# Expert layers of a decoder step: retrieval and gates in one pass with the U blocks, then one 512-column pass over V

## The chip, the core and the metric

The kernel runs on one core of a Trainium2 chip. The metric is the device time of one execution in microseconds (us). A core has five engines with instruction streams of their own, which wait for one another by semaphores: PE (TensorE, matrix products into PSUM), DVE (VectorE), ACT (ScalarE), POOL (GpSimd) and SP (SyncE, which here issues nearly all DMA transfers). PE's clock is granted at one of two levels, 2.4 GHz (1.00 in the profile) or 1.2 GHz (0.50).

## What is computed

One inference step of a two-layer decoder for 512 prompt tokens and 8 samples, 520 tokens of width 1024 in all. Layer 0 is a recurrent and attention mixer, layer 1 a convolution module; each is followed by an expert layer and a LayerNorm. The change touches the two expert layers alone:

```
def peer_ffn(x, w_q, sub_keys, u_tab, v_tab):      # cut
    q = (xb @ w_q).reshape(blk, PEER_HEADS, 2, PEER_HALF)
    s = jnp.einsum('thpd,phkd->thpk', q, sub_keys)
    sv, si = lax.top_k(s, PEER_TOPK)
    cand = sv[:, :, 0, :, None] + sv[:, :, 1, None, :]
    cand_idx = si[:, :, 0, :, None] * N_KEYS + si[:, :, 1, None, :]
    top_s, top_pos = lax.top_k(cand..., PEER_TOPK)
    idx = jnp.take_along_axis(cand_idx..., top_pos, axis=-1)
    g = jax.nn.softmax(top_s, axis=-1)
    act = jax.nn.gelu(jnp.einsum('thkd,td->thk', u_tab[idx], xb))
    return jnp.einsum('thk,thkd->td', g * act, v_tab[idx])
```

There are 16384 experts, 8 heads, and 16 picks per head, so a token has 128 of them.

## The kernel before

The kernel gathers nothing per token. It computes the hidden value of every expert for every token and multiplies it by a gate, which is zero for experts that were not picked. Experts come in 128 blocks of 128. A **U block** is 48 products of 128x128 weights with 260 token columns: 8 slices of the model width, two halves of the 520 tokens, and three products each, because every operand is split into a high part and the remainder (uh and ul, xh and xl, in a rounded fp32 type) and three of the four cross products are summed. ACT makes the high part (L1516), DVE the remainder (L1380). A **V block** is the same count of products with roles changed.

Each expert layer is three stages, one after the other, with a barrier between:

- `peer_retrieve`: 16 steps. PE projects the queries of half a head (48 products, L1227 to L1229) and multiplies them with the keys (five score products); DVE searches the top 16 of each token, and splits the next slab of the projection matrix.
- `peer_gates`: five tiles of 104 tokens. DVE picks the best 16 of the pairs of a tile. Then for eight tokens at a time it makes two one-hot matrices per token, `onej` (L1388) and `onei` times weight (L1389), whose product on PE (L1486) is the gate of all 16384 experts for that token. ACT copies it from PSUM into the tile's gate buffer `g` (L1528). PE runs one U block beside each such batch, so 20 of them in a tile, 108 in this stage; gelu (L1523) gives the hidden values. SP stores those after each block (L1568), and the gate buffer in eight stores of 832 KB, one behind each of the first eight blocks of the next tile (L1574). A tile's first copy of gates waits until all eight stores of the tile before have landed.
- `peer_experts`: 32 groups of four V blocks. Hidden values and gates come back from memory, DVE multiplies them (L1819), and splits the product (L1823, L1825). ACT and DVE split V (L1760, L1814). PE does the products of a group for eight slices of the output into two pairs of PSUM banks (L1733 to L1735), and DVE adds each slice to the sum `r` in SBUF (L1832). The first five groups run beside the last 20 U blocks.

Order on each engine is the order in which the code is written; no scheduler changes it. In the loop of batches ACT does uh, gelu, and then the two copies of gates; DVE does ul, and then the one-hots, up to a batch ahead of PE, into two buffers. SP is one queue of DMA issues, so what stands behind a wait there waits too. A U or V block is loaded into a ring of two buffers, and a slot is free again when the block in it is split.

Of the kernel before, what the change touches and what calls it, by code (L numbers as in the profile page):

```python
# [20 lines left out]
F32 = mybir.dt.float32  # L21
# [7 lines left out]
P = 128  # L29
# [5 lines left out]
TT, NT = 104, 5  # L35
# [20 lines left out]
GB = 4  # L56
NG = NK // GB
SELECT, PER_TILE = 8, 20
EXTRA = SELECT
AHEAD = PER_TILE * NT + EXTRA  # L60
FRESH = (NK - AHEAD) // GB

# [1090 lines left out]
class Split:  # L1153


    def __init__(self, s):
        self.xh = s.sb("xh", [P, KC, T], F32R)
        self.xl = s.sb("xl", [P, KC, T], F32R)
        self.u = s.sb("u", [P, 2, KC, P])
        self.uh = s.sb("uh", [P, 2, KC, P], F32R)  # L1160
        self.ul = s.sb("ul", [P, 2, KC, P], F32R)

    def product(self, pe, k, bank, b):

        for h in range(2):
            o = k.ps[:, bank + h, 0:TH]
            t = slice(h * TH, (h + 1) * TH)
            for c in range(KC):
                pe.matmul(o, self.ul[:, b, c], self.xh[:, c, t], start=(c == 0), stop=False)  # L1169
                pe.matmul(o, self.uh[:, b, c], self.xl[:, c, t], start=False, stop=False)  # L1170
                mm = pe.matmul(o, self.uh[:, b, c], self.xh[:, c, t], start=False, stop=(c == KC - 1))  # L1171
        return mm


def peer_retrieve(nc, k, a, layer, sp_x, values, ranks):

    with Stage(nc, f"retrieve{layer}") as s:
        w = a["peer_wq"][layer]  # L1180
        slab = k.ring
        slab_h = s.sb("slab_h", [P, 2, KC, P], F32R)
        slab_l = s.sb("slab_l", [P, 2, KC, P], F32R)
        q = s.sb("q", [P, 2, T])
        keys = s.sb("keys", [P, HP, NK])
        rest = s.sb("rest", [TT, NT, NK])
        top = s.sb("top", [TT, NT, TOPK])
        topi = s.sb("topi", [TT, NT, TOPK], U32)
        landed = [s.sem(f"landed{b}") for b in range(2)]
        keys_landed = s.sem("keys_landed")  # L1190
        fetched = s.sem("fetched")
        slab_high = s.sem("slab_high")
        slab_split = s.sem("slab_split")
        summed = s.sem("summed")
        x_high = s.sem("x_high")
        q_copied = s.sem("q_copied")
        score_free = s.sem("score_free")
        score_ready = s.sem("score_ready")
        link = s.sem("link")
        x_split = s.sem("x_split")  # L1200
        score = [k.ps[0:TT, 4 + 2 * b:6 + 2 * b, :].rearrange("t a n -> t (a n)")[:, 0:NT * NK]
                 .rearrange("t (n m) -> t n m", m=NK) for b in range(2)]
        with s.block() as block:
            @block.sync
            def _(sp):
                for b in range(2):
                    sp.sem_inc(landed[b], 16)
                sp.dma_start(keys[:], a["peer_keys"][layer]).then_inc(keys_landed, 16)
                load_ahead(sp, [(sp_x.u[:, b], a["peer_u"][layer * NK + b]) for b in range(2)], fetched)
                with sp.Fori(0, HP // 2 - 1) as i:  # L1210
                    for b in range(2):
                        wait(sp, slab_split, 2 * i + b + 1)
                        sp.dma_start(slab[:, b], w[bass.ds(2 * i + 2 + b, 1)].rearrange("o p k m -> (o p) k m")
                                     ).then_inc(landed[b], 16)

            @block.tensor
            def _(pe):
                def project(i, b):
                    pe.wait_ge(slab_split, 2 * i + b + 1)
                    pe.wait_ge(q_copied, 2 * i + b + 1)  # L1220
                    for h in range(2):
                        o = k.ps[:, 2 * b + h, 0:TH]
                        t = slice(h * TH, (h + 1) * TH)
                        for c in range(KC):
                            if isinstance(i, int) and i == 0 and b == 0 and h == 0:
                                pe.wait_ge(x_split, c + 1)
                            pe.matmul(o, slab_l[:, b, c], sp_x.xh[:, c, t], start=(c == 0), stop=False)  # L1227
                            pe.matmul(o, slab_h[:, b, c], sp_x.xl[:, c, t], start=False, stop=False)
                            mm = pe.matmul(o, slab_h[:, b, c], sp_x.xh[:, c, t], start=False, stop=(c == KC - 1))  # L1229
                    mm.then_inc(summed, 1)  # L1230

                def scores(i, b):
                    n = 2 * i + b
                    pe.wait_ge(q_copied, n + 3)
                    pe.wait_ge(score_free, n + 1)
                    for t in range(NT):
# [7 lines left out]
                with pe.Fori(0, HP // 2 - 1) as i:  # L1244
                    project(i, 1)
                    scores(i, 0)
                    project(i + 1, 0)
                    scores(i, 1)
# [359 lines left out]

# [508 lines left out]
```

## Time and profile before

| | us |
|---|---|
| runs (three), median | 4715.54 |
| lowest and highest run | 4713.71, 4717.1 |
| span of the profiled execution | 4713.5 |
| PE busy | 4391.2, 93% of the span |
| DVE busy | 2862.9, 61% |
| ACT busy | 1151.9, 24% |
| mean granted clock of PE | 0.946 |

The profiled execution is timed from its first to its last instruction; 4713.5 us stand for it here. Below, a row of the timeline gives start, duration, engine, line, operation, what is written and read, shape and count, and in brackets how long the engine had stood idle before, and what ended that. A duration goes from start to the end of the result, so products in a stream, which overlap, are better read by the distance of their starts. A row of the windows gives a stretch, its length, then for PE, weight loads, DVE, ACT and POOL the busy time with the count of instructions, then PE's clock, the share of the DMA engines and GB/s.

### The profile page before, as it was taken

Reading aid. Unit: us, or ns where it says so; the run is one execution under the profiler, and the core shown is the slowest. Engines: PE = TensorE matmul, PEld = TensorE weight load, DVE = VectorE, ACT = ScalarE, POOL = GpSimd, SP = SyncE. Lnnn points to the kernel's source line nnn. Section 1 sums busy time; section 2 is a strip of 40 time slices with the busy share of each in tenths; the row PEclk is TensorE's granted clock in tenths of the full one; section 3 lists DMA queues with packets and bytes.
Section 4 is the critical chain, followed back from the end, with each engine's and each line's share of the span. In section 5 each row is a group of like instructions: output and inputs, shape, how many; then the busy total and the mean of one; then the engine's idle time right before and its main releaser. Section 6 shows DMA issues by size and latency. Waiting matters only on the chain. (4 is left out here: it accounts for less than half of the span.)

```text
span 4713.5 us, 91695 instructions
## 1 busy us (share of the span) xinstructions
PE 4391.2 (93%) x33800; PEld 4208.7 (89%) x33800; DVE 2862.9 (61%) x6816; ACT 1151.9 (24%) x1581; POOL 5.3 (0%) x11
## 2 busy tenths in 40 slices
PE   8677997889999999999999896889999999999998
PEld 8656676889999999999998846889999999999997
DVE  3641104877766734677776474977776634677775
ACT  2100003123333321211111344133333322111111
POOL 0000000000000000000000000000000000000000
PEclk9876768999999999999999998999999999999999
DMA  3012421135544563455552201135544463555552
GB/s 109 14 65 99 169 90 68 61 93 176 169 140 149 167 215 108 160 186 180 185 180 100 74 16 67 49 105 177 172 157 146 149 218 103 172 187 188 180 185 81
DMA packets 256621, 625.63 MB, mean 133 GB/s; under 512 B 22401, under 2 KB 104450, under 8 KB 255874
## 3 DMA queue, kind: packets, MB, share of 16 engines
q1 hardware_dynamic: 247298, 603.21, 38.8%
q10 hardware_dynamic: 9216, 20.98, 1.2%
q8 instruction: 69, 1.13, 0.1%
q14 instruction: 38, 0.31, 0.0%
HBM read 492.05 MB, written 131.93 MB: 132 GB/s over the span
## 5 line engine op out<-in xcount | busy, mean ns | idle before, releaser
L1169 PE MATMUL ps<-peer_xh,peer_ul 128*128 128x260 f32 x4096 | 1171.2, 286 | 49.4 <-DVE peer_ul L1380 32.5
L1170 PE MATMUL ps<-peer_xl,peer_uh 128*128 128x260 f32 x4096 | 1159.5, 283 | 0.0
L1171 PE MATMUL ps<-peer_xh,peer_uh 128*128 128x260 f32 x4096 | 1158.4, 283 | 0.0
L1169 PEld LDWEIGHTS ps<-peer_xh,peer_ul 128*128 128x128 f32 x4096 | 775.2, 189 | 50.2 <-DVE peer_ul L1380 32.9
L1170 PEld LDWEIGHTS ps<-peer_xl,peer_uh 128*128 128x128 f32 x4096 | 775.5, 189 | 0.0
L1171 PEld LDWEIGHTS ps<-peer_xh,peer_uh 128*128 128x128 f32 x4096 | 775.0, 189 | 0.0
L1735 PE MATMUL ps<-experts_gh,experts_vh 128*128 128x260 f32 x2304 | 650.7, 282 | 0.0
L1734 PE MATMUL ps<-experts_gl,experts_vh 128*128 128x260 f32 x2304 | 649.7, 282 | 0.0
L1733 PE MATMUL ps<-experts_gh,experts_vl 128*128 128x260 f32 x2304 | 649.2, 282 | 0.0
L1832 DVE TENSOR_TENSOR peer_out_r<-peer_out_r,ps 128x520 f32<-128x520 f32 x512 | 354.6, 693 | 432.5 <-PE ps L1735 432.5
L1380 DVE TENSOR_TENSOR peer_ul<-peer_u,peer_uh 128x1024 fp32r<-128x1024 f32 x220 | 269.2, 1224 | 453.6 <-ACT peer_uh L1516 450.1
L1733 PE MATMUL ps<-experts_gh,peer_xl 128*128 128x260 f32 x1792 | 507.1, 283 | 0.0
L1734 PE MATMUL ps<-experts_gl,peer_xh 128*128 128x260 f32 x1792 | 506.8, 283 | 0.0
L1735 PE MATMUL ps<-experts_gh,peer_xh 128*128 128x260 f32 x1792 | 506.6, 283 | 0.0
L1516 ACT ACTIVATE peer_uh<-peer_u 128x1024 fp32r<-128x1024 f32 x220 | 232.6, 1058 | 958.0 <-PE ps L1171 927.2
L1735 PEld LDWEIGHTS ps<-experts_gh,experts_vh 128*128 128x128 f32 x2304 | 434.4, 189 | 0.0
L1734 PEld LDWEIGHTS ps<-experts_gl,experts_vh 128*128 128x128 f32 x2304 | 433.3, 188 | 0.0
L1733 PEld LDWEIGHTS ps<-experts_gh,experts_vl 128*128 128x128 f32 x2304 | 433.3, 188 | 0.0
L1389 DVE TENSOR_SCALAR gates_onei<-iota,gates_cols 128x128 f32<-128x128 f32 x1040 | 352.9, 339 | 0.0
L1733 PEld LDWEIGHTS ps<-experts_gh,peer_xl 128*128 128x128 f32 x1792 | 338.1, 189 | 0.0
L1735 PEld LDWEIGHTS ps<-experts_gh,peer_xh 128*128 128x128 f32 x1792 | 337.6, 188 | 0.0
L1734 PEld LDWEIGHTS ps<-experts_gl,peer_xh 128*128 128x128 f32 x1792 | 337.0, 188 | 0.0
(325 smaller groups left out, 6914.4 us busy)
## 6 DMA issues: line engine op xcount, KB each, us to landing
peer_u<-peer_u SPq DMA_DIRECT2D x256, 512.0 KB, 3.9
experts_v<-peer_v SPq DMA_DIRECT2D x256, 512.0 KB, 3.3
gates<-gates_g SPq DMA_DIRECT2D x80, 832.0 KB, 5.8
experts_g<-gates SPq DMA_DIRECT2D x64, 1040.0 KB, 7.2
hidden<-gates_hid SPq DMA_DIRECT2D x216, 260.0 KB, 4.1
experts_act<-hidden SPq DMA_DIRECT2D x216, 260.0 KB, 3.5
pa_ct<-cache ACTq DMA_DIRECT2D x64, 320.0 KB, 7.8
pa_ct<-cache SPq DMA_DIRECT2D x64, 320.0 KB, 8.2
```

The source lines that it names most:

```text
L1169: pe.matmul(o, self.ul[:, b, c], self.xh[:, c, t], start=(c == 0), stop=False)
L1170: pe.matmul(o, self.uh[:, b, c], self.xl[:, c, t], start=False, stop=False)
L1171: mm = pe.matmul(o, self.uh[:, b, c], self.xh[:, c, t], start=False, stop=(c == KC - 1))
L1380: v.tensor_tensor(sp_x.ul[:, b % 2], sp_x.u[:, b % 2], sp_x.uh[:, b % 2].bitcast(F32), ALU.subtract).then_inc(u_split, 1)
L1389: ins = v.tensor_scalar(onei[:, b % 2, n], k.iota[:], cols[:, 0, tok], cols[:, 2, tok], ALU.is_equal, ALU.mult)
L1516: act.activation(sp_x.uh[:, b % 2], sp_x.u[:, b % 2], ACT.Copy).then_inc(u_high, 1)
L1733: pe.matmul(o, vl[:, b, f], gh[:, par, b, t], start=(b == 0), stop=False)
L1734: pe.matmul(o, vh[:, b, f], gl[:, par, b, t], start=False, stop=False)
L1735: mm = pe.matmul(o, vh[:, b, f], gh[:, par, b, t], start=False, stop=(b == GB - 1))
L1832: v.tensor_tensor(rc, rc, k.ps[:, 4 + 2 * (c % 2):6 + 2 * (c % 2), 0:TH], ALU.add).then_inc(y_free, 1)
```

## The change

One function, `peer_experts`, takes the place of the three stages of each expert layer.

- **U blocks beside everything.** A step of the retrieval is now projection n+1, scores n, and U block n. Tiles have 128 tokens. The tile of the samples is picked first, then prompt tile 0, beside 16 plain U blocks; for four prompt tiles there are 4 plain U blocks and 16 batches of eight tokens, each followed by a U block; another 16 U blocks come last. Splits run three blocks ahead of PE in four slots (`uh`, `ul`), loads five ahead through a ring of two that U and V share.
- **One-hots in three instructions** for a batch of eight tokens: two compares of 128x1024 (L1857, L1858) and a multiplication by the weight (L1861), where there were 16 instructions of 128x128.
- **Gates in pieces** of 32 tokens, in two buffers. A piece is stored in four stores of 512 KB (L1351), one behind each of the next four batches; ACT's first copy into a buffer (L1626) waits until all four stores of the piece before in the same buffer have landed.
- **One V pass.** The 512 prompt columns of all 128 V blocks go into eight PSUM accumulators of one bank each, 24 products of 512 columns for a block. DVE adds nothing on the way; it reads the eight banks at the end.
- **Samples apart.** They have no dense gates. POOL gathers the 8 x 128 picked rows of V (8 transfers of 512 KB) and their hidden values by indirect DMA, when the U blocks are done. After the last V block, 64 fp32 products of one column make their sum.

The core of the diff, with the new functions:

```diff
+                    for b in range(4):
+                        project(4 * i + b + 1, b + 1)
+                        scores(4 * i + b, b)
+                        hidden(4 * i + b, b)
...
+                with pe.Fori(0, NP) as t:
+                    first = ONES + PER_TILE * t
+                    for b in range(PLAIN - 1):
+                        hidden(first + b, b)
+                    turn_picks(t + 1)
+                    hidden(first + PLAIN - 1, PLAIN - 1)
+                    with pe.Fori(0, BATCHES // 4) as v:
+                        for b in range(4):
+                            gates(BATCHES * t + 4 * v + b, b)
+                            hidden(first + PLAIN + 4 * v + b, b)
...
+                def out(m, b, first=False, last=False):
+
+                    pe.wait_ge(split_done, NK + m + 1)
+                    pe.wait_ge(a_ready, m + 1)
+                    for c in chunks:
...
+                        pe.matmul(k.ps[:, c, :], ul[:, b % 4, c], ah[:, b % 2], start=first, stop=False)
+                        pe.matmul(k.ps[:, c, :], uh[:, b % 4, c], al[:, b % 2], start=False, stop=False)
+                        mm = pe.matmul(k.ps[:, c, :], uh[:, b % 4, c], ah[:, b % 2], start=False, stop=last)
...
+                for n in range(TS):
+                    for c in range(KC):
+                        mm = pe.matmul(y_of[:, c * TS + n:c * TS + n + 1], rows[:, n, c * P:(c + 1) * P], sact[:, n:n + 1],
+                                       start=True, stop=True)
...
+                def high(n, b, behind_gelu=False):
+
+                    act_e.wait_ge(landed[b % 2], 8 * (n - b % 2) + 16)
+                    if not behind_gelu and (not isinstance(n, int) or n >= 4):
+                        act_e.wait_ge(block_done, n - 3)
+                    act_e.activation(uh[:, b % 4], u[:, b % 2], ACT.Copy).then_inc(high_done, 1)
...
+                def copy_gates(n, b, v):
+
+                    for m in range(2):
+                        act_e.wait_ge(g_ready, 2 * n + m + 5)
+                        at = BT * (b % PT) + 4 * m
+                        act_e.activation(g[:, v % 2, :, at:at + 4], k.ps[:, 4 + m, :].rearrange("j (t i) -> j i t", t=4), ACT.Copy
+                                         ).then_inc(g_free, 1)
...
+                    for v in range(BATCHES // 4):
+                        for b in range(4):
+                            if b == 0:
+                                act_e.wait_ge(g_stored[v % 2], 64 * (2 * t + v // 2) + 64)
+                            copy_gates(BATCHES * t + 4 * v + b, b, v)
+                            plain(first + PLAIN + 4 * v + b, b)
...
+                def low(n, b):
+
+                    v.wait_ge(high_done, n + 1)
+                    v.tensor_tensor(ul[:, b % 4], u[:, b % 2], uh[:, b % 4].bitcast(F32), ALU.subtract).then_inc(split_done, 1)
...
+                def one_hot(n, at, b):
+
+                    tok = slice(at, at + BT)
+                    v.wait_ge(g_ready, 2 * n + 2)
+                    v.tensor_tensor(onej[:, b % 2], bc(k.iota[:], 1, BT), bc(cols[:, 1, tok], 2, NK), ALU.is_equal)
...
+                    for b in range(PER_TILE):
+                        low(first + b + LOW, b + LOW)
...
+                        at = b - PLAIN + 1
+                        if 0 <= at < BATCHES:
+                            one_hot(BATCHES * t + at, BT * at, at)
+                        if not last and b in PIECES:
+                            select(PIECES[b], t + 2, t + 1, chain, STEPS * (t + 2))
```

Here `plain` on ACT is `high` of a block three ahead and then gelu, and on SP the load of a block five ahead and then the store of a block's hidden values; `select` is one piece of the search for the next tile's picks.

On ACT, a round of the batch loop before. `peer_uh` is the high part of a U block, `gates_hid` the hidden values, `gates_g` the gate buffer:

```order
L1513 ISA
L1516 ACTIVATE peer_uh<-peer_u 128x1024
L1522 ISA
L1523 ACTIVATE gates_hid<-ps 128x520
L1527 ISA
L1528 ACTIVATE gates_g<-ps 128x128x4
L1527 REGISTER_ALU
L1528 ACTIVATE gates_g<-ps 128x128x4
```

The same round on ACT now, with `experts_act` the hidden values and `experts_over_b_g` the two piece buffers:

```order
L1624 ISA
L1626 ACTIVATE experts_over_b_g<-ps 128x128x4
L1624 REGISTER_ALU
L1626 ACTIVATE experts_over_b_g<-ps 128x128x4
L1609 ACTIVATE experts_uh<-experts_u 128x1024
L1612 REGISTER_ALU
L1613 ISA
L1614 ACTIVATE experts_act<-ps 128x520
```

The two copies of gates moved from behind the high part and gelu to ahead of both.

On DVE, the start of a round before; the last two instructions repeat for eight tokens:

```order
L1380 TENSOR_TENSOR peer_ul<-peer_u,peer_uh 128x1024
L1385 REGISTER_ALU
L1388 ISA
L1388 TENSOR_SCALAR gates_onej<-iota,gates_cols 128x128
L1389 ISA
L1389 TENSOR_SCALAR gates_onei<-iota,gates_cols 128x128
```

And a round on DVE now; between the last instruction and the next round's first a piece of the search may stand:

```order
L1712 TENSOR_TENSOR experts_ul<-experts_u,experts_uh 128x1024
L1856 ISA
L1857 TENSOR_TENSOR experts_over_a_onej<-iota,experts_cols 128x1024
L1858 TENSOR_TENSOR experts_over_a_onei<-iota,experts_cols 128x1024
L98 REGISTER_ALU
L1861 TENSOR_TENSOR experts_over_a_onei<-experts_over_a_onei,experts_cols 128x1024
```

The remainder of a U block still stands ahead of the one-hots, but it belongs to a block three ahead, and the one-hots are those of the next batch.

On SP, the stores of gates before, from the start of a tile:

```order
L1574 DMA gates<-gates_g 128x4x416
L90 ISA
L1560 ISA
L1560 DMA peer_u<-peer_u 128x1024
L1568 ISA
L1568 DMA hidden<-gates_hid 128x520
L1574 ISA
```

And now, in the last three quarters of a tile's batches and the plain blocks after them:

```order
L1333 DMA experts_u<-peer_u 128x1024
L1343 ISA
L1343 DMA hidden<-experts_act 128x520
L1351 ISA
L1351 DMA gates<-experts_over_b_g 128x4x256
L1333 ISA
```

A store of gates moved from ahead of a block's load and store to behind them, and comes four times for a quarter of a tile where it came eight times for a tile.

## Rows read from the trace of the kernel before

**Rows 1.** The page, busy time by engine: us, share of the span, instructions.

```profile
PE 4391.2 (93%) x33800; PEld 4208.7 (89%) x33800; DVE 2862.9 (61%) x6816; ACT 1151.9 (24%) x1581; POOL 5.3 (0%) x11
```

**Rows 2.** Windows: retrieval, gates stage and V pass of layer 0, 100 us each.

```profile
850.00:950.00 100.00, 84.17 (x689) 81.77 (x688) 91.92 (x512) 16.71 (x23) 0.00 (x0) 1.00 0.16 53
1100.00:1200.00 100.00, 100.00 (x849) 100.00 (x848) 74.09 (x232) 36.88 (x51) 0.00 (x0) 1.00 0.59 187
2000.00:2100.00 100.00, 100.00 (x838) 100.00 (x838) 73.65 (x105) 18.66 (x18) 0.00 (x0) 1.00 0.53 180
```

**Rows 3.** Timeline: borders of the stages of both expert layers, in order of time.

```profile
815.12 0.33 SPq L1208 DMA_DIRECT2D retrieve_keys<-peer_keys  x1
...
820.68 0.58 PE L1227 MATMUL ps<-peer_xh,retrieve_slab_l 128*128 128x260 f32 x1 [18.91 <-DMA retrieve_keys<-peer_keys]
...
968.79 0.58 PE L1169 MATMUL ps<-peer_xh,peer_ul 128*128 128x260 f32 x1 [16.45 <-DVE peer_ul L1380]
...
1716.26 0.58 PE L1169 MATMUL ps<-peer_xh,peer_ul 128*128 128x260 f32 x1 [8.67 <-DVEq L1858]
...
2568.68 0.69 DVE L1832 TENSOR_TENSOR peer_out_r<-peer_out_r,ps 128x520 f32<-128x520 f32 x1 [2.17 <-PE ps L1735]
...
2928.75 0.59 PE L1227 MATMUL ps<-peer_xh,retrieve_slab_l 128*128 128x260 f32 x1 [18.12 <-DMA retrieve_keys<-peer_keys]
...
4675.21 0.69 DVE L1832 TENSOR_TENSOR peer_out_r<-peer_out_r,ps 128x520 f32<-128x520 f32 x1 [2.17 <-PE ps L1735]
```

**Rows 4.** Timeline: one round of the batch loop on PE, ACT and DVE.

```profile
1193.02 1.95 PE L1486 MATMUL ps<-gates_onei,gates_onej 128*128 128x128 f32 x16
1194.72 0.37 PE L1169 MATMUL ps<-peer_xh,peer_ul 128*128 128x260 f32 x1
...
1200.53 1.95 PE L1486 MATMUL ps<-gates_onei,gates_onej 128*128 128x128 f32 x16
...
1193.21 1.06 ACT L1516 ACTIVATE peer_uh<-peer_u 128x1024 fp32r<-128x1024 f32 x1 [4.92 <-PE ps L1171]
...
1194.66 1.08 ACT L1528 ACTIVATE gates_g<-ps 128x512 f32 x2
...
1194.30 1.23 DVE L1380 TENSOR_TENSOR peer_ul<-peer_u,peer_uh 128x1024 fp32r<-128x1024 f32 x1 [2.61 <-ACT peer_uh L1516]
1195.44 0.28 DVE L1388 TENSOR_SCALAR gates_onej<-iota,gates_cols 128x128 f32<-128x128 f32 x1
```

**Rows 5.** Timeline: compares of 104x2048 on DVE in the search for picks.

```profile
992.05 2.29 DVE L1440 TENSOR_TENSOR gates_pick<-gates_ra,iota 104x2048 f32<-104x2048 f32 x1
994.26 2.29 DVE L1440 TENSOR_TENSOR gates_pick<-gates_rb,iota 104x2048 f32<-104x2048 f32 x1
```

**Rows 6.** Gate stores: the page's DMA issues (us to landing), and ACT's wait.

```profile
gates<-gates_g SPq DMA_DIRECT2D x80, 832.0 KB, 5.8
...
1161.28 1.09 ACT L1528 ACTIVATE gates_g<-ps 128x512 f32 x2 [4.03 <-DMA gates<-gates_g]
```

**Rows 7.** Windows and timeline: PE's clock in an idle stretch of the mixer.

```profile
312.00:315.00 3.00, 0.00 (x0) 0.00 (x0) 3.00 (x6) 0.00 (x0) 0.00 (x0) 1.00 0.00 0
315.00:317.30 2.30, 0.00 (x0) 0.03 (x1) 1.54 (x3) 0.00 (x0) 0.00 (x0) 0.55 0.00 0
317.30:321.00 3.70, 3.70 (x9) 2.90 (x10) 0.00 (x0) 0.00 (x0) 0.00 (x0) 0.50 0.55 169
```

**Rows 8.** Timeline: fp32 products of 260 columns in the mixer, on PE.

```profile
330.33 21.25 PE L768 MATMUL ps<-layer_wide,uq_wuq 128*64 128x260 f32 x96
```

**Rows 9.** Timeline: gate times hidden value and its remainder, on DVE, V pass.

```profile
2145.45 0.69 DVE L1819 TENSOR_TENSOR experts_gated<-experts_act,experts_g 128x520 f32<-128x520 f32 x1
...
2146.64 0.70 DVE L1825 TENSOR_TENSOR experts_gl<-experts_gated,experts_gh 128x520 fp32r<-128x520 f32 x1
```

**Rows 10.** Windows: PE on fp32 products of four columns in the sample attention.

```profile
491.00:496.00 5.00, 5.00 (x36) 4.53 (x34) 3.68 (x3) 0.82 (x3) 0.00 (x0) 1.00 0.83 311
498.00:502.00 4.00, 4.00 (x18) 3.90 (x18) 0.00 (x0) 0.00 (x0) 0.00 (x0) 0.50 0.00 0
```

More of the change, by code:

```diff
@@ L34 @@
 TH = T // 2
-TT, NT = 104, 5
+TT, NT = 128, 5
+NP = NT - 1
 H = 4
@@ L1330, in peer_gates, with __init__, row, sb @@
-def peer_gates(nc, k, a, layer, sp_x, values, ranks):
-    with Stage(nc, f"gates{layer}") as s:
+class Overlay:
+    def __init__(self, nc, s, name, size):
+        self.nc, self.name = nc, f"{s.name}_{name}"
+        self.at = (nc.sbuf_base + 31) // 32 * 32
+        self.end = self.at + size
+        s.sb(name, [P, size // 4 + 16])
+    def row(self):
+        return Row(self)
+class Row:
+    def __init__(self, over):
+        self.over, self.at = over, over.at
+    def sb(self, name, shape, dt=F32):
+        n = 4
+        for d in shape[1:]:
+            n *= d
+        t = self.over.nc.alloc_sbuf_tensor_at(f"{self.over.name}_{name}", shape, dt, offset=self.at)
+        self.at += (n + 31) // 32 * 32
+        assert self.at <= self.over.end, (name, self.at - self.over.end)
+        return t
@@ new lines, in peer_experts @@
+        topi = first.sb("topi", [TT, NT, TOPK], U32)
+        then = over.row()
+        g = then.sb("g", [P, 2, NK, QT])
+        gg = g[:].rearrange("p a (q i) t -> p a q (i t)", q=NQ).rearrange("p a q (i t) -> p a q i t", i=GB)
+        slab = k.ring
+        wq = a["peer_wq"][layer]
+        hidden_of = [k.ps[:, 2 * b:2 * b + 2, 0:TH] for b in range(2)]
+        q_of, y_of = k.ps[:, 4:6, 0:TH], k.ps[:, 4, 0:KC * TS]
+        score = (k.ps[0:TT, 6:8, :].rearrange("t a n -> t (a n)")[:, 0:NT * NK].rearrange("t (n m) -> t n m", m=NK))
@@ new lines, in find @@
+                def find(i, last=False):
+                    chain = Chain(v, link)
+                    for b in range(4):
+                        if not last or b + 2 < 4:
+                            slab_low(4 * i + b + 2, b + 2)
+                        low(4 * i + b + LOW, b + LOW)
+                        search(i, b, chain, 16 * i)
+                    assert chain.n == 16
+                with v.Fori(0, HP // 4 - 1) as i:
+                    find(i)
+                find(HP // 4 - 1, True)
@@ L1399, in _, with select @@
+                def select(piece, n, t, chain, base):
                     tile = bass.ds(t, 1)
@@ new lines, in _, with pair @@
+                for n in range(TAIL, NK):
+                    low(n + LOW, n + LOW)
+                def pair(i):
+                    for par in range(2):
+                        for b in range(GB):
+                            m = 2 * GB * i + GB * par + b
+                            gate(m, b, par)
+                            if not isinstance(m, int) or m + LOW < NK:
+                                low(NK + m + LOW, b + LOW)
+                pair(0)
+                with v.Fori(1, NG // 2 - 1) as i:
+                    pair(i)
```

1159 lines of the change are left out of this document (535 added, 624 removed).

## Prediction

> **What bounds the kernel now.** I read the engine table first: PE is busy for 93% of the span [rows 1], so the time is PE's work plus the places where PE stands still. The windows by stage come next [rows 2]. In the gates stage and in the V pass PE is busy for 100.00 of 100 us at clock 1.00: 838 matmuls of 260 columns in 100 us are 0.1193 us each, 5.73 us for a block of 48. In the retrieval PE has 84.2 of 100 and DVE 91.9: 689 matmuls over 58 per step (48 and 10) are 11.9 steps of 8.4 us, in which DVE works 7.7 us. There DVE sets the pace. The timeline of the borders gives the frame [rows 3]: keys are asked for at 815.12, the last V sum ends at 2568.68 + 0.69 = 2569.37, so the expert layer takes 1754.3 us. In layer 1 the first projection is at 2928.75; with the same 5.56 us from keys to projection it starts at 2923.19, and the last sum ends at 4675.90: 1752.7 us. Both layers together are three quarters of the span, and nothing outside them changes.
>
> **Part 1, the start.** Keys now stand behind one U load of half their size on SP's queue. Without it keys to projection took 5.56 us [rows 3]; half as much again would be 8.3; I take 7.0. The first projection runs partly at half clock, as PE has stood idle (18.91 us before it in [rows 3]): I take 8.0 where 5.73 is full clock, and the copy of its result to q adds 1.0 before the second. Second projection at 16.0.
>
> **Part 2, retrieval with U blocks.** A step of PE is now a projection, five score products (10 records; 16 of the same 128 columns take 1.70 us [rows 4], so 1.07) and a U block: 12.5 us. DVE has its 7.7 us plus one more split of 1.14 (1194.30 to 1195.44 [rows 4]), 8.9 us, so it drops off the path and PE runs through. 15 projections, 16 score sets and 16 U blocks: 85.9 + 17.1 + 91.6 = 194.6. The two searches for gates lie beside 16 U blocks and one transposition, 91.6 + 0.6. Reached: 302.8 us after the start, with 32 U blocks done. Before, keys to the first U block took 153.7 us (815.12 to 968.79 [rows 3]) and 32 blocks are 183.3 more, 337 in all. About 34 us are gained here.
>
> **Part 3, the batches.** Before, ACT first made uh and then copied gates, and DVE took ul at the start of a round, with a whole round for its one-hots: PE did gates and a block in 1200.53 - 1193.02 = 7.51 us with no idle [rows 4]. After, the order on ACT is copy, copy, uh, gelu, and on DVE ul, then the three one-hot instructions. That closes a ring. From the first gates product of a batch: both halves are in PSUM after 1.95; the second copy starts 0.03 later and holds ACT 0.49 (two copies in 1.08, of which the last ends 0.59 after its start); uh starts at 2.47 and takes 1.06; ul starts at 3.56 and holds DVE 1.14; the two compares of 1024 elements hold 1.14 each (half of 992.05 to 994.26 with its fixed part [rows 5]); the second ends 1.22 after its start, at 7.06; then 0.10 of waiting for its own result, the multiplication 1.22, and 0.06 to PE: 8.44. I add 0.04 for register work. So 8.48 against PE's own 7.51, a stall of 0.97 in 64 batches of a layer, 62 us. Bounds: 0.7 if the wakes cost nothing and the compares run at half of 2.21; 1.3 if each of the six links costs 0.05 more.
>
> **Part 4, the gate stores.** The piece buffers are two, and ACT's copy for pieces 3 and 4 of a tile waits for the last store of the piece two before. SP issues that store behind the hidden store of the batch just ended, about 1.4 us after PE ended that block. Before, 832 KB landed 5.8 us after issue in the median [rows 6]; 512 KB I take at 4.5 (bounds 3.5 and 8, the latter since ACT waited 4.03 us at 1161.28 [rows 6]). The first copy then starts near 5.1 instead of 1.05 and the second 3.7 later than it would. PE stands idle for over 4.5 us there. In an idle stretch of PE the clock was 1.00 from 312 to 315, 0.55 on the mean of its last 2.3 us, and PE came back at 0.50 [rows 7]; the gates of a batch would then take some 1.7 more, or nothing if the clock holds, and I add 1.0. Eight waits of 4.7 are 38 us a layer. Before, a copy waited too, but once a tile, and PE stayed at 100.00 [rows 2]. A tile: 4 x 5.73 + 0.6 + 16 x 8.48 + 2 x 4.7 = 168.6; four are 674.6. Reached: 977.4. Eight tokens fewer save 1.7 us.
>
> **Part 5, tail and V pass.** 16 plain blocks, 91.6, and 0.8 for the first split of activations: 1069.8. A V block is 24 matmuls of 512 columns. At 2.4 GHz 512 columns are 213.3 ns. Records of fp32 products, 260 columns at two cycles each, 216.7 ns, took 21.25 / 96 = 221 ns with the last one's ending in it [rows 8], so some 4 ns above their stream: 0.217 us, 5.21 a block, 666.6 for 128. The other end keeps the 11 ns that 260 columns show (119.3 less 108.3): 0.2243, 689. It was 128 x 5.73 = 733, so 66 us are gained. The chain behind it fits: block done, uh 1.06, ul 1.14, multiplication to subtraction 1.19 and 0.70 [rows 4, 9], with wakes 4.4 of 5.21. DVE's eight sums per group vanish.
>
> **Part 6, the samples.** 64 fp32 products of one column stand after the last V block with nothing beside them. They are 128 records. The nearest, with four columns, took 5.0 us for 36 at clock 1.00, and 2 us later, with nothing but more of them between, 4.0 for 18 at 0.50 [rows 10]: 0.139 and 0.222 each. I take 36 at the first price and 92 at the second: 25.4. All at full clock with a fifth off for the narrower product is 14, all at half clock 29. The gather lies under the V pass; its 4 MB cost nothing as long as a V load may land in about 8 us rather than its few. Reached: 1736.4 + 25.4 = 1761.8.
>
> **Sum.** Against the profiled execution: 1761.8 - 1754.3 = +7.5, 1761.8 - 1752.7 = +9.1, and +1.7 for a LayerNorm that begins at half clock: 4713.5 + 18.3 = 4731.8. A run lies 2.0 above the span (4715.54 median): 4734 us. The gains of a layer (34 here, 66 in V, 2 for tokens, 8 at the seam before the V stage, where PE stood for 8.67 [rows 3]) are eaten by the ring (62), the stores (38) and the column tail (25).
>
> **Rivals.** *Stores in time (faster).* The place is the copy for the third and fourth piece; its price is 38 us a layer, 4734 - 76 = 4658. It decides if a 512 KB store lands within 1 us of need, or if ACT reaches that copy late enough. For it: the store of the first quarter of a buffer is long done. Against it: the last quarter is issued only after the batch before. To get back to no change it would have to land in 3.1 us instead of 4.5. *No ring at all (faster).* If one-hots were made a batch earlier than I read, both stalls fall: 100 us a layer, 4534. The order on DVE speaks against it. *The 11 ns stay (slower).* 22.5 a layer, 4779. For it: 260 columns at full clock show them in every block. Against it: fp32 records, as long as these, show less than half of that [rows 8]. *V chain binds (slower).* If gather and loads push V's landing or ul past the 0.8 us of slack by 0.25, 128 blocks cost 32 us: 4798. *Columns nearly free (faster).* If issue and not columns set the pace, a 512-column product costs what one of 260 does, 0.1193: the pass is 366 us and the run 4734 - 2 x 300 = 4134. Against it: twice the cycles took almost twice the time [rows 8]. The Trainium skill, TensorE: Matmul & The Clock Gate, section "Back-to-back issue gap", points this way: sustained, about 131 ns for a matmul of 512 columns and 81 for 128. By it the pass would be 402 us, an estimate from the page. The trace speaks against it where it can be asked: 260 columns take 119.3 ns, little less than the page gives to twice as many [rows 2].
>
> **How the numbers follow.** My forecast has 0.60, with an own spread of some 35 us (ring 0.7 to 1.3, tail 14 to 29, stores), so it splits into 0.07 faster, 0.13 same, 0.40 slower. Stores in time 0.12, no ring 0.05, free columns 0.01: faster. The 11 ns 0.15, V chain 0.07: slower. What this kernel's measurement can tell from no change is 0.2%, 9.4 us. Faster 0.25, same 0.13, slower 0.62. The range runs from stores in time to between the slow rivals, 4655 to 4790; outside lie no ring, free columns, and the worst of each slow case.
>
> **What would show it.** In the after trace: PE 100% beside the search; batches 8.3 to 8.7 us apart with PE waiting for DVE's multiplication; eight waits of ACT on the gate store in a layer, PE idle 4 to 5 us at each; V matmuls 0.217 apart with no idle; 128 short records at the end in 20 to 28 us, clock falling to 0.50. I am wrong if the batches are 7.5 apart, if V matmuls are 0.224 or more apart, or if PE idles in the V pass.

## The result, and the profile after

The changed kernel takes 4778.65 us (median of four runs, 4777.26 to 4780.59), against 4714.62 for the kernel before in the same comparison. The ratio is 1.0136, with a 95% interval of 1.0122 to 1.0151. The forecast was 4734 in a range of 4655 to 4790: the direction and the range held, but the change costs 64 us where 18 were forecast. Some 45 us had to be found.

The engine table, which answers to [rows 1] (busy us, share of the span, instructions):

```profile
PE 4399.3 (92%) x27880; PEld 3959.3 (83%) x27880; DVE 2527.4 (53%) x4636; ACT 1170.9 (25%) x1569; POOL 38.5 (1%) x43
```

PE is busy for about as long as before, with 27880 instructions instead of 33800, in a longer span. So the profile says at first sight that PE's work is no shorter. The windows answer to [rows 2]: retrieval beside U blocks, batches, and V pass of layer 0 (the stretch, its length, busy time and count of PE, weight loads, DVE, ACT and POOL, then PE's clock):

```profile
900.00:1000.00 100.00, 100.00 (x842) 100.00 (x842) 71.56 (x352) 27.40 (x35) 0.00 (x0) 1.00 0.32 105
1300.00:1400.00 100.00, 89.16 (x724) 87.16 (x723) 64.72 (x100) 33.16 (x47) 0.00 (x0) 0.98 0.40 134
2300.00:2400.00 100.00, 100.00 (x443) 82.86 (x442) 53.73 (x73) 20.15 (x19) 0.00 (x0) 1.00 0.56 187
```

The retrieval is no longer DVE's: PE is at 100.00. The batches hold PE at 89, with the clock slightly under 1. In the V pass PE is at 100.00 too, but with 443 products in 100 us, which is 0.226 us for one and not 0.217 (those cut by the window's edges are counted too; the distance of starts below gives 0.2267). That one number is the miss. The timeline of the borders, which answers to [rows 3], gives the lengths of the parts:

```profile
814.94 0.33 SPq L1372 DMA_DIRECT2D experts_u<-peer_u  x1
...
1881.21 0.40 PE L1571 MATMUL ps<-experts_over_a_ah,experts_ul 128*128 128x512 f32 x1
...
2577.33 0.39 PE L1573 MATMUL ps<-experts_over_a_ah,experts_uh 128*128 128x512 f32 x1
...
2601.02 0.22 DVE L1923 SCALAR_TENSOR_TENSOR peer_x_then_r_r<-x,ps 128x64 f32<-128x64 f32 x1 [22.58 <-PE ps L1592]
...
2956.32 0.33 SPq L1372 DMA_DIRECT2D experts_u<-peer_u  x1
...
4021.38 0.40 PE L1571 MATMUL ps<-experts_over_a_ah,experts_ul 128*128 128x512 f32 x1
...
4717.72 23.45 PE L1592 MATMUL ps<-experts_sact,experts_over_x_rows 128*128 128x1 f32 x128
```

Layer 0 starts at 814.94, layer 1 at 2956.32. The first V product comes 1066.3 and 1065.1 us later, against 1069.8 forecast. From there to the end of the last V product (its start and 0.22) it is 696.3 us in both layers, against 666.6. 3072 products in 696.3 us are 0.2267 each. The one-column products then take 23.4 us, against 25.4, and a layer ends with DVE's addition behind them (2601.02 and 0.22 in layer 0). Against my sum of 1761.8 a layer takes 1786.3 and 1785.1: +29.7 in V, -4 before it, -2 behind it.

One round of the batch loop on PE, ACT and DVE, which answers to [rows 4]:

```profile
1242.30 2.05 PE L1526 MATMUL ps<-experts_over_a_onei,experts_over_a_onej 128*128 128x128 f32 x16 [0.85 <-DVE experts_over_a_onei L1861]
...
1243.49 0.60 ACT L1626 ACTIVATE experts_over_b_g<-ps 128x512 f32<-128x512 f32 x1 [1.40 <-PE ps L1526]
1244.38 0.60 ACT L1626 ACTIVATE experts_over_b_g<-ps 128x512 f32<-128x512 f32 x1 [0.30 <-PE ps L1526]
1244.87 1.05 ACT L1609 ACTIVATE experts_uh<-experts_u 128x1024 fp32r<-128x1024 f32 x1
...
1245.96 1.23 DVE L1712 TENSOR_TENSOR experts_ul<-experts_u,experts_uh 128x1024 fp32r<-128x1024 f32 x1 [3.79 <-ACT experts_uh L1609]
1247.10 1.22 DVE L1857 TENSOR_TENSOR experts_over_a_onej<-iota,experts_cols 128x1024 f32<-128x1024 f32 x1
1248.23 1.22 DVE L1858 TENSOR_TENSOR experts_over_a_onei<-iota,experts_cols 128x1024 f32<-128x1024 f32 x1
...
1250.92 2.05 PE L1526 MATMUL ps<-experts_over_a_onei,experts_over_a_onej 128*128 128x128 f32 x16 [0.83 <-DVE experts_over_a_onei L1861]
```

The ring is there as drawn: gates, copy, copy, uh right behind, ul 0.04 behind uh, compare, compare, and PE waits for DVE's multiplication. Rounds are 8.62 apart (1250.92 - 1242.30) where I had 8.48 and PE's own round was 7.51.

The wait for the gate stores, and PE's clock around it (timeline, then windows):

```profile
1212.97 2.05 PE L1526 MATMUL ps<-experts_over_a_onei,experts_over_a_onej 128*128 128x128 f32 x16 [0.82 <-DVE experts_over_a_onei L1861]
...
1213.51 0.38 SPq L1351 DMA_DIRECT2D gates<-experts_over_b_g  x1
...
1223.59 3.52 PE L1526 MATMUL ps<-experts_over_a_onei,experts_over_a_onej 128*128 128x128 f32 x16 [2.82 <-DVE experts_over_a_onei L1861]
...
1233.68 2.05 PE L1526 MATMUL ps<-experts_over_a_onei,experts_over_a_onej 128*128 128x128 f32 x16 [0.82 <-DVE experts_over_a_onei L1861]
...
1429.44 2.05 PE L1526 MATMUL ps<-experts_over_a_onei,experts_over_a_onej 128*128 128x128 f32 x16 [2.81 <-DVE experts_over_a_onei L1861]
```

```profile
1212.00:1223.50 11.50, 7.95 (x66) 7.60 (x64) 5.61 (x6) 6.12 (x8) 0.00 (x0) 0.99 0.34 119
1223.60:1226.00 2.40, 2.40 (x11) 2.40 (x12) 2.05 (x1) 0.30 (x1) 0.00 (x0) 0.50 0.91 323
```

The batch at 1212.97 is the first of a third piece. The store that frees its buffer is issued at 1213.51, and the next batch starts 10.62 later instead of 8.62: 2.0 for the wait. Its gates take 3.52 instead of 2.05 at a clock of 0.50, and the batch after starts 10.09 later: 1.47 for the clock. So this wait costs 3.5 in place of my 4.7. Not every wait costs the clock: at 1429.44 PE had stood for 2.81 as well, and its gates took 2.05. Of the sixteen waits of the trace eleven were followed by slower gates (2.50 to 3.78) and five by gates of 2.05. Over all sixteen the wait is 2.0 us, where I had 3.7, and the clock 1.0 on the mean, as I had it: 3.0 together, 48 us in the two layers. The wait is shorter because a store of 512 KB lands sooner than the 4.5 I took. The page's row of DMA issues (median us to landing last) answers to [rows 6]:

```profile
gates<-experts_over_b_g SPq DMA_DIRECT2D x128, 512.0 KB, 2.9
```

The one-column products behind the V pass, in the windows that answer to [rows 10]:

```profile
2577.00:2581.00 4.00, 4.00 (x36) 3.88 (x34) 1.44 (x3) 0.00 (x0) 0.00 (x0) 1.00 0.00 0
2581.00:2601.00 20.00, 19.99 (x98) 19.90 (x97) 0.00 (x0) 0.00 (x0) 0.00 (x0) 0.52 0.00 1
```

36 records in the first 4 us, the first four of them still V's, then half the clock (0.52 on the mean of the stretch) and 98 in 20 us: the shape I had taken from the four-column products.

### The profile page after: what moved, and what is told of

Read it like the earlier page. It is cut to its first block and busy times, and to the rows that moved or that the text cites. A ratio compares the mean times of both kernels' runs of the same rounds, so it can differ in the third digit from the quotient of the medians.

```text
span 4778.8 us, 75691 instructions
## 1 busy us (share of the span) xinstructions
PE 4399.3 (92%) x27880; PEld 3959.3 (83%) x27880; DVE 2527.4 (53%) x4636; ACT 1170.9 (25%) x1569; POOL 38.5 (1%) x43
## 5 line engine op out<-in xcount | busy, mean ns | idle before, releaser
L1712 DVE TENSOR_TENSOR experts_ul<-experts_u,experts_uh 128x1024 fp32r<-128x1024 f32 x512 | 627.3, 1226 | 1264.0 <-ACT experts_uh L1609 1263.7
L1509 PE MATMUL ps<-peer_x_then_r_xh,experts_ul 128*128 128x260 f32 x4096 | 1175.3, 287 | 0.0
L1510 PE MATMUL ps<-experts_over_x_xl,experts_uh 128*128 128x260 f32 x4096 | 1159.3, 283 | 0.0
L1511 PE MATMUL ps<-peer_x_then_r_xh,experts_uh 128*128 128x260 f32 x4096 | 1157.3, 283 | 0.0
L1573 PE MATMUL ps<-experts_over_a_ah,experts_uh 128*128 128x512 f32 x2048 | 797.7, 390 | 0.0
L1571 PE MATMUL ps<-experts_over_a_ah,experts_ul 128*128 128x512 f32 x2048 | 797.7, 389 | 0.0
L1572 PE MATMUL ps<-experts_over_a_al,experts_uh 128*128 128x512 f32 x2048 | 797.6, 389 | 0.0
L1510 PEld LDWEIGHTS ps<-experts_over_x_xl,experts_uh 128*128 128x128 f32 x4096 | 774.8, 189 | 0.0
L1509 PEld LDWEIGHTS ps<-peer_x_then_r_xh,experts_ul 128*128 128x128 f32 x4096 | 774.3, 189 | 0.0
L1511 PEld LDWEIGHTS ps<-peer_x_then_r_xh,experts_uh 128*128 128x128 f32 x4096 | 774.1, 189 | 0.0
L1626 ACT ACTIVATE experts_over_b_g<-ps 128x512 f32<-128x512 f32 x256 | 151.2, 597 | 275.2 <-PE ps L1526 224.4
L1861 DVE TENSOR_TENSOR experts_over_a_onei<-experts_over_a_onei,experts_cols 128x1024 f32<-128x1024 f32 x128 | 156.9, 1226 | 11.7 <-DVE experts_over_a_onei L1858 0.9
```

Source lines behind the costliest of these rows:

```text
L1509: pe.matmul(o, ul[:, b % 4, c], xh[:, c, t], start=(c == 0), stop=False)
L1510: pe.matmul(o, uh[:, b % 4, c], xl[:, c, t], start=False, stop=False)
L1511: mm = pe.matmul(o, uh[:, b % 4, c], xh[:, c, t], start=False, stop=(c == KC - 1))
L1571: pe.matmul(k.ps[:, c, :], ul[:, b % 4, c], ah[:, b % 2], start=first, stop=False)
L1572: pe.matmul(k.ps[:, c, :], uh[:, b % 4, c], al[:, b % 2], start=False, stop=False)
L1573: mm = pe.matmul(k.ps[:, c, :], uh[:, b % 4, c], ah[:, b % 2], start=False, stop=last)
```

## Experiments

Differences from the changed kernel are taken from its 4778.65. The kernel before, measured again beside the experiments, took 4713.58 and 4713.24, some 1 us less than above, so a microsecond or two between two runs says nothing.

**What a product of the V pass costs.** Two runs ask for it in different ways. The first splits each 512-column product in two.

```diff
-                        pe.matmul(k.ps[:, c, :], ul[:, b % 4, c], ah[:, b % 2], start=first, stop=False)
-                        pe.matmul(k.ps[:, c, :], uh[:, b % 4, c], al[:, b % 2], start=False, stop=False)
-                        mm = pe.matmul(k.ps[:, c, :], uh[:, b % 4, c], ah[:, b % 2], start=False, stop=last)
+                        for t in (slice(0, TP),) if first or last else (slice(0, TP // 2), slice(TP // 2, TP)):
+                            o = k.ps[:, c, t]
+                            pe.matmul(o, ul[:, b % 4, c], ah[:, b % 2, t], start=first, stop=False)
+                            pe.matmul(o, uh[:, b % 4, c], al[:, b % 2, t], start=False, stop=False)
+                            mm = pe.matmul(o, uh[:, b % 4, c], ah[:, b % 2, t], start=False, stop=last)
```

> Only the V pass is changed: each product of 512 columns becomes two of 256 (first and last block stay whole), 6048 more products in the two layers. In the changed kernel a product of 512 columns takes 0.226 us where I had taken 0.217, and 260 columns take 0.1193. Theory A, a fixed cost of some 11 ns in every product of the rounded type at full clock: 256 columns take 106.7 + 11 = 0.1177, a block 5.65 us instead of 5.42, the run 4779 + 2 x 29 = about 4837. Theory B, a rate limit of 0.226 / 512 us per column and no fixed part: 0.113 each, the run unchanged at 4779. Theory C, half and half as a line through 260 and 512 columns gives (9.2 ns and 0.4234 ns a column): 0.1176, 4835; A and C are not told apart here, only from B.

It took 4862.04 us, ratio 1.0312 (1.0295 to 1.0329) to the kernel before. The window of its V pass:

```profile
2300.00:2400.00 100.00, 100.00 (x835) 100.00 (x835) 51.86 (x70) 18.21 (x18) 0.00 (x0) 1.00 0.55 185
```

835 products of 256 columns in 100 us are 0.1198 each, 13 ns above their 106.7. The run grew by 83.4 us for 6048 more products, 13.8 ns for each. A pure rate, theory B, is ruled out: there is a fixed part in every product. It is larger than the 11 ns of 260 columns, so the size was missed by 25 us.

The second puts rows of products alone behind the end of the changed kernel, with no DMA, DVE or ACT beside them (except in the last row, which has DVE and ACT). Two of the ten rows, the others alike:

```diff
+                for i in range(192):
+                    pe.matmul(k.ps[:, i % 8, 0:384], w[:, i % 8], m[:, i // 24, 0:384], start=True, stop=True)
...
+                for i in range(192):
+                    pe.matmul(k.ps[:, i % 8, 0:512], wb[:, i % 8], mb[:, i // 24], start=True, stop=True)
```

> The changed kernel with ten rows of 192 (fp32: 96) products behind its end, while all other engines and all DMA queues stand still, and the last row with DVE and ACT busy. Rounded type with 512, 384, 256, 128 columns, bf16 with 512 and 256, fp32 with 512 and 256, rounded type with one weight matrix for all, rounded type with busy neighbours. Theory A, a fixed cost per product of that type: 512 columns 0.225, 384 0.171, 256 0.118, 128 0.064 or more; bf16 without it 0.214 to 0.217 and 0.107 to 0.110; fp32 records as before, 4 ns above their cycles. Theory D, the neighbours cost it (ACT, DVE and DMA share the memory): quiet rows of 512 columns take 0.214 to 0.217, and only the last row 0.226. Theory E, changing weights cost it: the row with one weight matrix takes 0.214 to 0.217, the others 0.225. If bf16 takes 0.131 for 512 columns the rival of nearly free columns lives for that type.

The view by line gives the count, duration in ns (min, median, max) and the start of the first and last in us. In order: the rounded type (shown as f32) with 384, 256 and 128 columns; bf16 with 512 and 256; fp32 with 256 (192 records of 96 products); the rounded type with 512 columns and one weight matrix; and with 512 and busy neighbours:

```profile
L2099 PE MATMUL ps<-bench_m,bench_w x192: 333/334/346, 4830.1 to 4863.3; 128*128 128x384 f32 x192
...
L2101 PE MATMUL ps<-bench_m,bench_w x192: 278/283/283, 4863.5 to 4886.4; 128*128 128x256 f32 x192
...
L2103 PE MATMUL ps<-bench_m,bench_w x192: 224/274/280, 4886.5 to 4907.8; 128*128 128x128 f32 x192
...
L2105 PE MATMUL ps<-bench_mb,bench_wb x192: 379/379/390, 4907.9 to 4949.1; 128*128 128x512 bf16 x192
...
L2107 PE MATMUL ps<-bench_mb,bench_wb x192: 272/273/273, 4949.3 to 4970.2; 128*128 128x256 bf16 x192
...
L2111 PE MATMUL ps<-x x192: 379/379/379, 5052.7 to 5093.9; 128*128 128x256 f32 x192
...
L2113 PE MATMUL ps<-bench_m,bench_w x192: 387/389/579, 5093.9 to 5137.5; 128*128 128x512 f32 x192
...
L2116 PE MATMUL ps<-bench_m,bench_w x192: 388/389/389, 5137.7 to 5181.0; 128*128 128x512 f32 x192
```

The distance of starts is the stretch over 191. (Of the two rows not shown, the first begins at half clock, and fp32 with 512 columns takes 0.4293 a record, 2.6 ns above two cycles a column.) Rounded type: 384 columns 0.1738, 256 columns 0.1199, 512 beside busy DVE and ACT 0.2267; these are 13.8, 13.2 and 13.4 ns above their columns at 2.4 GHz. bf16: 0.2157 and 0.1094, only 2.4 and 2.7 above. fp32 of 256 columns: 0.2157 a record, 2.4 above two cycles a column. So theory A holds. D falls, as quiet products cost the same as those in the kernel (256 columns 0.1199 against 0.1198 in v_halves) and as those with busy neighbours. E falls, as one weight matrix for all was no cheaper (0.228); its weights are still loaded before each product, so E asks about changing weights and not about loading them. A weight load lasts 188 ns in the rounded type and 98 in bf16, which could have been the difference, but in the fp32 row it lasts 190, before records nearly as long (0.2157), and they show 2.4: the length of the load alone is not it. Nor are columns nearly free in bf16. The rounded type at 128 columns takes 0.1115, hardly less than at 256.

A third run asks why 260 columns showed 11 ns where 256 and 512 show 13. Two of its nine rows:

```diff
+                for i in range(192):
+                    pe.matmul(k.ps[:, i // 24, 0:512], w[:, i % 8], m[:, i // 24, 0:512], start=i % 24 == 0, stop=i % 24 == 23)
+                for i in range(192):
+                    pe.matmul(k.ps[:, i % 8, 0:508], w[:, i % 8], m[:, i // 24, 0:508], start=True, stop=True)
```

> The changed kernel with nine rows of 192 products of the rounded type behind its end, all else still: 512 columns to eight banks in turn, 512 columns summed 24 times in one bank, 508, 508 from the fifth column on, 260, 256, 256 from the fifth column on, 252, 264. In the kernels 260 columns take 0.1193 (11 ns above their stream) but 256 take 0.1198 (13 ns), and 512 take 0.226 (12.6). Theory, sums: it is the writing of the same bank that costs less or more: then row two differs from row one. Theory, columns: the fixed part depends on how many columns or where they start, 260 takes 0.1193 and 256 0.1199 here too, and 508 about 0.2227 where 512 takes 0.226. If 260 and 256 both show 13 ns, the difference comes from the kernels around them.

In order: 512 columns summed in one bank, 508, 508 from the fifth column on, 260, 256, 256 from the fifth column on.

```profile
L2087 PE MATMUL ps<-bench_m,bench_w x192: 389/389/389, 4824.7 to 4868.0; 128*128 128x512 f32 x192
...
L2089 PE MATMUL ps<-bench_m,bench_w x192: 385/388/395, 4868.3 to 4911.7; 128*128 128x508 f32 x192
...
L2091 PE MATMUL ps<-bench_m,bench_w x192: 385/391/394, 4912.0 to 4955.3; 128*128 128x508 f32 x192
...
L2093 PE MATMUL ps<-bench_m,bench_w x192: 277/281/283, 4955.5 to 4978.2; 128*128 128x260 f32 x192
...
L2095 PE MATMUL ps<-bench_m,bench_w x192: 274/283/283, 4978.3 to 5001.2; 128*128 128x256 f32 x192
...
L2097 PE MATMUL ps<-bench_m,bench_w x192: 278/281/287, 5001.3 to 5024.0; 128*128 128x256 f32 x192
```

512 in one bank take 0.2267, as in eight in turn, so summing is not it. 508 columns take 0.2272, no less than 512. 260 take 0.1188 and 256 take 0.1199: four more columns are cheaper. But 256 columns from the fifth on take 0.1188 too, and 508 from the fifth on take 0.2267. So the fixed part goes with the count of columns and with the column that they start at, from 10.5 to 15.5 ns in these rows (252 and 264 columns lie between), in no order that I can name. It is a property of the product, not of the kernel around it. Why it is so stays open.

**Is the price of a product all of the miss?** This run gives the V pass nearly the price I had put in, by bf16 operands (high part and remainder in bf16, three products as before; V and gated hidden values so keep fewer bits). Its core:

```diff
-        ah = then.sb("ah", [P, 2, TP], F32R)
-        al = then.sb("al", [P, 2, TP], F32R)
+        ah = then.sb("ah", [P, 2, TP], BF16)
+        al = then.sb("al", [P, 2, TP], BF16)
...
+        vh = then.sb("vh", [P, 4, KC, 2 * P], BF16)
+        vl = then.sb("vl", [P, 4, KC, 2 * P], BF16)
```

> The changed kernel with the operands of the V pass alone in bf16 (high part and remainder, three products as before), so V and the gated hidden values keep some 16 bits instead of more; U blocks stay in the rounded fp32 type. It gives the V products the price that I had put into the sum. Theory, the type's fixed cost is what the forecast lacked: 512 columns take 0.2157 as in the quiet row of bf16, not 0.226; 3072 x 0.0102 = 31 us a layer, 4779 - 63 = 4716. Rival, the place of the missing 45 us is elsewhere (a slack of the V chain, the gather): the pass then keeps its length of 696 us and the run stays within 10 us of 4779. If products of 512 columns are nearly free in bf16, the pass falls to the 4.4 us chain of ACT and DVE, 563 us, and the run to about 4513.

It took 4716.72 us, ratio 1.0009 (0.9999 to 1.0018; its ten runs lie between 4711.72 and 4720.31). That is 62 us less than the changed kernel, where 63 were expected. Two products of its V pass, 39 apart:

```profile
2303.10 0.38 PE L1581 MATMUL ps<-experts_over_a_ah,experts_over_u_vl 128*128 128x512 bf16 x1
...
2311.52 0.38 PE L1581 MATMUL ps<-experts_over_a_ah,experts_over_u_vl 128*128 128x512 bf16 x1
```

8.42 us over 39 products are 0.2159 each, a little under the 0.217 that I took: 3072 of them are 3 us less in a layer than my 666.6. At my price the run would thus have taken some 7 us more, about 4724, which is 10 below my 4734. So the price of a V product explains the miss and more; the rest of the sum was too dear by some 10 us, much as the -4 and -2 of a layer above say.

**The ring and the stores.** The next runs take one wait away each. First ACT's order in a batch, uh ahead of the copies and of the wait for the store:

```diff
+                            high(first + PLAIN + 4 * v + b + LOW, b + LOW)
                             if b == 0:
                                 act_e.wait_ge(g_stored[v % 2], 64 * (2 * t + v // 2) + 64)
                             copy_gates(BATCHES * t + 4 * v + b, b, v)
-                            plain(first + PLAIN + 4 * v + b, b)
+                            gelu(first + PLAIN + 4 * v + b, b)
```

> Only ACT's order in a batch is changed: the high part of the block three ahead comes before the two copies of gates (and before the wait for the gate stores), gelu stays last. Theory: the ring gates, copy, uh, ul, one-hots, gates is cut, so one-hots are made a batch ahead again. Batches 7.5 to 7.6 us apart instead of 8.62, 60 x 1.05 = 63 us a layer; and since uh no longer stands behind the wait for the store, the eight waits (2.0 for the wait and 1.5 for half clock each) vanish too, 28 a layer. 4779 - 2 x 91 = about 4597. Rival: PE is bound by something else in the batch, DVE's 7.1 us of work or the two PSUM halves: then 4700 to 4779.

It took 4611.36 us, 167 less than the changed kernel and 2.2% less than the kernel before (0.9781, 0.9765 to 0.9798). Batches on PE, and the window of the same stretch as above:

```profile
1140.57 2.05 PE L1526 MATMUL ps<-experts_over_a_onei,experts_over_a_onej 128*128 128x128 f32 x16 [1.27 <-DVE experts_over_a_onei L1862]
...
1148.18 1.95 PE L1526 MATMUL ps<-experts_over_a_onei,experts_over_a_onej 128*128 128x128 f32 x16
...
1155.72 1.95 PE L1526 MATMUL ps<-experts_over_a_onei,experts_over_a_onej 128*128 128x128 f32 x16
```

```profile
1300.00:1400.00 100.00, 99.33 (x844) 99.13 (x843) 78.03 (x87) 35.94 (x55) 0.00 (x0) 1.00 0.46 158
```

Rounds are 7.54 apart and PE is at 99.33 where it had 89.16. The ring was real, and the store waits are nearly hidden with it: at six of the sixteen places PE still stands for 0.67 us. The run is 14 us above the 4597 that was expected: a wait had cost 3.0 and not 3.5, and the ring 60 a layer and not 63 (next run).

Only SP's order, so that a piece is stored behind two batches instead of four:

```diff
-                            if v:
-                                store_gates(PT * t + v - 1, (v - 1) % 2, b)
+                            if v and b < 2:
+                                store_gates(PT * t + v - 1, (v - 1) % 2, 2 * b)
+                                store_gates(PT * t + v - 1, (v - 1) % 2, 2 * b + 1)
```

> Only SP's order is changed: the four stores of a gate piece go out behind the first two batches after it, two at a time, instead of one behind each of four. Theory: the store has landed a batch before the copy into its buffer, so the 16 waits vanish: 2.0 us of wait and 1.5 of half clock each, 56 us in all, 4779 - 56 = 4723; batches stay 8.62 apart. Rival: two stores at once delay the U load behind them on the queue, and the wait moves to uh: no change, 4770 to 4785.

It took 4731.49 us (1.0038, 1.0024 to 1.0052), 47 less than the changed kernel, so the 16 waits cost 2.9 each: the 3.0 of the trace above, and not the 3.5 of the one wait that the expectation went by. The batches at the place where the wait was:

```profile
1210.06 2.05 PE L1527 MATMUL ps<-experts_over_a_onei,experts_over_a_onej 128*128 128x128 f32 x16 [0.83 <-DVE experts_over_a_onei L1862]
...
1218.68 2.05 PE L1527 MATMUL ps<-experts_over_a_onei,experts_over_a_onej 128*128 128x128 f32 x16 [0.85 <-DVE experts_over_a_onei L1862]
```

8.62 apart, no more: the wait is gone and the ring alone is left. With 47 for the stores, 120 of uh_first's 167 are the ring's, 60 a layer; I had 62.

Then uh first, but behind the wait:

```diff
                             if b == 0:
                                 act_e.wait_ge(g_stored[v % 2], 64 * (2 * t + v // 2) + 64)
+                            high(first + PLAIN + 4 * v + b + LOW, b + LOW)
                             copy_gates(BATCHES * t + 4 * v + b, b, v)
```

> As uh_first, but the high part stands behind the wait for the gate stores again, and ahead of the two copies. The ring is cut, the wait is still in front of uh. Theory, the wait cost time because uh and with it ul and the one-hots stood behind it: a store lands some 4 us after the block before ended, then uh 1.06, ul 1.14 and one-hots 3.6 make 9.9 us against 7.5, so about 2.4 us in each of 16 waits, 38 us: 4611 + 38 = 4650. Rival, the wait is harmless once the ring is cut, since the one-hots are then a batch ahead: 4611.

It took 4684.21 us (0.9940, 0.9924 to 0.9957): 73 more than uh_first, where 38 were expected and the rival said none. One of its waits, the batches before it and behind it:

```profile
1393.82 1.95 PE L1526 MATMUL ps<-experts_over_a_onei,experts_over_a_onej 128*128 128x128 f32 x16
...
1404.35 3.78 PE L1526 MATMUL ps<-experts_over_a_onei,experts_over_a_onej 128*128 128x128 f32 x16 [2.83 <-DVE experts_over_a_onei L1862]
...
1414.71 1.95 PE L1526 MATMUL ps<-experts_over_a_onei,experts_over_a_onej 128*128 128x128 f32 x16
```

PE stands for 2.83 and its gates take 3.78 instead of 1.95. The batch at the wait comes 10.53 behind the one before it and the next 10.36 later, where undisturbed rounds are 7.54: 3.0 for the wait and 2.8 for the clock, at one of the dearest places. Here all sixteen waits are followed by slower gates (2.76 to 3.78); on the mean a wait is 3.0 and the clock 2.0. Sixteen of these are 79, of which uh_first still pays some 5; the runs differ by 73. The idle time was forecast at 2.4; the clock's fall after it was not in the expectation. So the wait costs what stands behind it on ACT, and then the clock.

**Both remedies together.** uh first, with the V pass in bf16, its edits being those above:

> uh_first and v_bf16 together, as the version that should beat both kernels: 4611 - 63 = 4548 if the two are independent; if the V pass is then bound by ACT and DVE, not below 4513.

It took 4545.38 us, ratio 0.9647 (0.9631 to 0.9663), the fastest of all here. Batches and V pass in the windows:

```profile
1300.00:1400.00 100.00, 99.34 (x842) 99.14 (x841) 77.97 (x88) 35.94 (x55) 0.00 (x0) 1.00 0.46 155
2300.00:2400.00 100.00, 99.47 (x455) 45.37 (x464) 57.49 (x81) 20.06 (x19) 0.00 (x0) 1.00 0.62 206
```

PE is over 99% in both. The two gains add: 167 and 62 make 229, and 233 were found (4548 was expected).

## Why the forecast was right or wrong

**The step that failed is the price of a V product in Part 5.** Two rows stood for it. [Rows 8] are fp32 products, as long in time, and show 4 ns above their stream. [Rows 2] are products of the same type, half as long, and show 11. I went by the length of the product; the type decided. The rounded type pays 10.5 to 15.5 ns in each product at full clock in the rows from 252 columns up, bf16 and fp32 records some 2.5. A product took 0.2267 and not 0.217, so the V pass of a layer took 696.3 and not 666.6: 59 us too little in the two layers, against a miss of 45, since the other terms were some 14 too dear, 12 of them in the two layers. The rival "the 11 ns stay" named the mechanism and gave 4779, the measured time; I gave it 0.15. Even that rival's price, 0.2243, was 2.4 ns short of 0.2267. It met the time by luck, because other terms were too dear. V was to gain 66 us a layer and gained 37.

**Parts 1 and 2 held.** PE runs through the retrieval at 100.00 and DVE is off the path. The first product behind 32 U blocks comes 304.3 and 303.7 us after the start of a layer, against 302.8.

**Part 3 held in mechanism and size.** The ring runs as read from the order of ACT and DVE: 8.62 against 8.48. It is worth 60 us a layer by the runs, against 62.

**Part 4 held in mechanism and was too dear.** Sixteen waits are there, with PE standing for 2.7 to 2.9 us at each where I had said 4 to 5, at 3.0 in the trace and 2.9 by the run instead of 4.7. The store lands in 2.9 us; scaling the 5.8 us of [rows 6] to 4.5 was too careful. The clock's share is 1.0 on the mean, as I had it, but it comes as 0.5 to 1.8 at eleven waits and nothing at five. Parts 3 and 4 together, the four tiles, took 669.9 and 669.3 us a layer, against 674.6.

**Part 6 held.** 23.4 us against 25.4, clock falling on the way. This tail eats two thirds of what V gains.

**Rivals.** Stores in time, no ring and a binding V chain are out: the waits and the ring are in the trace, and PE is at 100.00 in the V pass. Nearly free columns are out for this type and for bf16. The 131 ns for 512 columns that the Trainium skill gives (TensorE: Matmul & The Clock Gate, section "Back-to-back issue gap") was met by no row here, the least being 215.7 ns.

## What to carry to other kernels

Price a product from rows of its own operand type, even where another type's rows match its length better, and price a fixed cost per instruction by the count of instructions that the change leaves. When an instruction is put ahead of another on an engine, draw the ring that it may close with the engines it waits for: here one line of order on ACT was worth 167 us, about as much as all gains of the change together (34, 37, 8 and 2 a layer, of which 8 and 2 are as forecast and were not measured apart). A wait of 2 to 3 us on PE is dearer than it looks if the clock falls meanwhile.

## What the runs showed of the hardware that was not expected

- At half clock the rounded type shows no fixed cost. These two products of the changed kernel's first projection, at a granted clock of 0.50, are 20 apart: 4.34 us, or 0.217 each, the 216.7 ns of 260 columns at 1.2 GHz, where the same take 119.3 and not 108.3 ns at full clock [rows 2]:

```profile
821.56 0.42 PE L1490 MATMUL ps<-experts_over_x_xl,experts_over_b_slab_h 128*128 128x260 f32 x1
...
825.90 0.42 PE L1489 MATMUL ps<-peer_x_then_r_xh,experts_over_b_slab_l 128*128 128x260 f32 x1
```

- 508 columns of that type take 0.2272 and 512 take 0.2267; 260 take 0.1188 and 256 take 0.1199, or 0.1188 when they start at the fifth column. Fewer columns are not always less time.
- PE came back at a clock of 0.50 from an idle stretch of only 2.82 us, and its next gates took 3.52 instead of 2.05. After other stretches of 2.81 to 2.86 us in the same trace the gates took 2.05: five waits of the sixteen left the clock as it was, and why those five did stays open. With 0.8 us of idle in each round the clock stayed at 0.99 (1212.00 to 1223.50 above).
